# First norm: GpSimd adds up all sixteen blocks and squares, TensorE takes two products behind the third up chunk

## The chip, the core and the metric

The kernel runs on one core of a Trainium2 chip. A core has TensorE (matrix products), VectorE, ScalarE and GpSimd (elementwise work), SyncE (here: DMA issues), an SBUF of 128 partitions and the PSUM banks into which TensorE writes. The profile calls them PE, DVE, ACT, POOL and SP. The metric is the device time of one execution in microseconds; the lower the better.

## The reference, cut to what matters

One step of a decoder layer over 304 tokens: 16 meta tokens and 256 prompt tokens, and 8 samples with 4 tokens each. After the mixers (sparse attention and pooling) comes the part that the change is about:

```python
mix = jnp.einsum('bqm,md->bqd', jnp.concatenate([a, m], axis=-1), w_out)
x = layer_norm(DEEPNORM_ALPHA * x + mix, ln1_g, ln1_b)      # the first norm
f, conv_state = conv_ffn(x, conv_prefix, w_up, conv_w, conv_b, w_down)
x = layer_norm(DEEPNORM_ALPHA * x + f, ln2_g, ln2_b)        # the second norm

def layer_norm(x, g, b):
    mu = jnp.mean(xf, axis=-1, keepdims=True)
    var = jnp.mean(jnp.square(xf - mu), axis=-1, keepdims=True)
    return (xf - mu) * lax.rsqrt(var + LN_EPS) * g + b
```

All is float32, the model width is 2048, the up projection has 11264 columns.

## The kernel before, in words

Activations lie transposed: channels on the 128 partitions, tokens along the row. The width of 2048 is 16 blocks `z1[:, k]` of 128 channels, each 128x290 (the 290 late tokens). The mean over channels is therefore a sum over partitions and over the 16 blocks; a product with a matrix of ones (`ones`) sums over partitions and, with 128 columns, puts the sum on every partition.

Each weight matrix comes in chunks of 128x1024 (512 KB) into a ring of three. ScalarE makes the high part (`hi`, `w_hi`, L1191), VectorE the rest (`lo`, `w_lo`, L1628), and TensorE takes three products for each 128x128 piece (L534 to L536). A chunk is 24 of these, for four banks of `G`; a slab is the four banks that one group of output columns needs. The chunks are numbered: AO (74 to 89) is the attention half of the output projection, four slabs of four chunks; UP0 (90 on) the up projection, 22 slabs of eight chunks; then the down projection. The high part of a chunk needs the ring slot, that is the end of the third chunk before it on TensorE (`chunk_used`). A slab's first product needs VectorE or ScalarE to have emptied that bank (`g_free`).

The instruction order of each engine is written out by hand and engines wait on semaphores only. In the AO slabs VectorE's order is, chunk by chunk, one `lo` and then: subtract a shift from blocks not yet summed (`unshift_partial`, L2080) or from the first four (`unshift`, L2027), and at each slab's end four additions out of PSUM (L2130), which free the banks. ScalarE squares the finished blocks into `sq` (`first_squares`, L1448) and writes `y_hi`, their product with the norm's factor.

The first three up slabs work on `y_hi`/`y_lo`, the blocks before they are normed (mean and deviation are put in afterwards, `put_norm_in`, L2190 and L2194, with two extra columns in each product). VectorE writes `y_lo` (`scaled_low`, L2061); up chunk c waits for the `y_lo` of its two blocks. From the fourth up slab on the normed blocks `x_hi`/`x_lo` are used (`x1_scale` L2068, `x1_high` L1456, `x1_rest` L2073).

The sums of the first norm: VectorE adds blocks 0 to 8 into `ln_a[:, 1]` and squares 0 to 4 into `ln_a[:, 2]` (`add_up`, L2085, twelve additions). Behind the first up chunk TensorE multiplies 32 columns of ones with these and with the blocks and squares that are left, each in one of four quarters of the array (`first_sums`, L985, 8 + 12 products). ScalarE and VectorE copy the two banks of partial sums to SBUF (L1499, L2143), and behind the second up chunk two products with the full ones matrix sum the partials over partitions (`first_spread`, L993). ScalarE keeps the mean (L1502), VectorE squares it (L2146) and makes the variance (L2148), ScalarE takes the root (L1504), VectorE the reciprocal (L2152). With the mean GpSimd centres fifteen blocks (`centre`, L1116). Up to then GpSimd has only `conv_context(0)` to do (two small copies, L1139), for which it waits until the state of the convolution has landed.

The second norm works in another way and has its own GpSimd additions (`gather`, L1127 and L1131): eleven of blocks and eleven of squares, each waiting on a semaphore for the one before it. Ahead of them GpSimd adds 16 residual blocks (L1167).

Of the kernel before, what the change touches and what calls it, by code (L numbers as in the profile page):

```python
# [6 lines left out]
D = 2048  # L7
# [71 lines left out]
FIRST_GATHERED = (8, 4)  # L79
# [38 lines left out]
def layer(nc, xT, w_iq, w_ik, w_in, w_out, w_up, w_down, kT_cache, v_cache, ik_cache, pages,  # L118
# [90 lines left out]
    ln_a = put("ln_a", [128, 5, NQ], f32, r4 + KB * NW * 4)  # L209
    assert r4 + KB * NW * 4 + 5 * NQ * 4 <= r5 + 2 * (PAST + TS) * 4  # L210
# [45 lines left out]
    with ExitStack() as ctx:  # L256
# [274 lines left out]
        def _(pe):  # L531
# [443 lines left out]
            def first_sums():  # L975

                pe.wait_ge(g_free, 4 * SL_UP)
                for acc, src, ready, squares_done, bank in ((1, z1q, z_gathered, 0, 1), (2, sq, sq_gathered, KB, 2)):
                    pe.wait_ge(ready, 1)
                    if squares_done:  # L980
                        pe.wait_ge(squared, squares_done)
                    first = FIRST_GATHERED[acc - 1]
                    for k in range(first, 16):
                        q = 32 * (k % 4)
                        mm = pe.matmul(A[q:q + 32, bank, 0:NQ], ones[:, 0:32], ln_a[:, acc] if k == first else src[:, k, :],  # L985
                                       start=k < first + 4, stop=k >= 12)
                    mm.then_inc(part_mm, 1)

            def first_spread():

                for bank, part, kept in ((3, 3, part_a), (0, 4, part_b)):
                    pe.wait_ge(kept, 1)
                    pe.matmul(A[:, bank, 0:NQ], ones[:], ln_a[:, part, :], start=True, stop=True).then_inc(total_mm, 1)  # L993

            def sums(z, tmp, slab, round_):

                n = z.shape[2]
                pe.wait_ge(z_gathered, 1 + GATHERED)
                pe.wait_ge(sq_gathered, 1 + GATHERED)
# [19 lines left out]
            def totals():  # L1019
# [3 lines left out]
                for bank, part, kept in ((0, 3, part_a), (3, 4, part_b)):  # L1023
                    pe.wait_ge(kept, 2)
# [21 lines left out]
            for i in range(YS):  # L1046
                for c in range(8):
# [3 lines left out]
                    if i == 0 and c == 0:  # L1051
                        first_sums()
                    if i == 0 and c == 1:
                        first_spread()
# [21 lines left out]
        def _(pool):  # L1076
# [40 lines left out]

            def gather(z, tmp):

                for k in range(1, 12):  # L1120
# [24 lines left out]
            conv_context(0)  # L1145
            pool.wait_ge(y_low, KB + 1)
# [27 lines left out]
        def _(act):  # L1174
# [323 lines left out]
            act.wait_ge(part_mm, 1)  # L1498
            act.activation(ln_a[:, 3], A[:, 1, 0:NQ], ACT.Copy).then_inc(part_a, 1)  # L1499
# [876 lines left out]
```

## Time and profile before

| | us |
|---|---|
| median of 3 runs | 1306.37 |
| lowest and highest run | 1303.91, 1306.65 |
| the profiled execution | 1304.71 |
| its span | 1303.1 |
| TensorE busy | 1289.0 (99%) |
| VectorE busy | 789.4 (61%) |
| ScalarE busy | 598.4 (46%) |
| GpSimd busy | 189.3 (15%) |

Busy shares are means over the whole span. TensorE's matrix products are pipelined, so the time between two starts, not the length of one record, is what a product costs. The stretch that the change is about is 400 to 470 us; in it the granted clock of TensorE was 1.00 throughout. Shares of the whole span don't tell how full an engine is there.

### The profile page before, as it was taken

What the parts mean: (1) busy time and instruction counts of PE and PEld (TensorE: products, weight loads), DVE (VectorE), ACT (ScalarE), POOL (GpSimd) and SP (SyncE); (2) the same over time, 40 slices, a digit from 0 to 9 for tenths busy, and PEclk for the clock granted to TensorE, in tenths of its full rate; (3) what the DMA queues carried; (4) which work ended last, traced back from release to release, by engine and by line L of the source; (5) the groups of instructions that cost most, each with busy time, mean ns of one, the idle gap of its engine ahead of it and who ended that gap; (6) DMA issues with size and microseconds to landing.
All of it is one profiled execution on the core that took longest, in us unless ns stands there. A gap on an engine that the chain in (4) does not pass through costs nothing.

```text
span 1303.1 us, 25379 instructions
## 1 busy us (share of the span) xinstructions
PE 1289.0 (99%) x9672; PEld 1208.1 (93%) x9672; DVE 789.4 (61%) x1305; ACT 598.4 (46%) x976; POOL 189.3 (15%) x303
## 2 busy tenths in 40 slices
PE   9999999999999999999999999999999999999998
PEld 9988777776779999999999999999999999999997
DVE  5657877774446898755565566556555635443444
ACT  5443332344335576654554465455545433333433
POOL 4520000013310120110010001001100500120201
PEclk9999999999999999999999999999999999999999
DMA  9868899989976455555555555555555655555552
GB/s 271 243 199 312 306 382 360 291 315 389 388 263 220 145 162 163 161 171 169 164 152 173 165 158 171 169 162 161 169 170 164 187 166 165 170 163 165 163 175 89
DMA packets 101021, 271.39 MB, mean 208 GB/s; under 512 B 13370, under 2 KB 23939, under 8 KB 100771
## 3 DMA queue, kind: packets, MB, share of 16 engines
q1 hardware_dynamic: 85010, 221.74, 54.7%
q10 hardware_dynamic: 8464, 28.88, 6.7%
q0 software_dynamic: 7424, 19.15, 4.1%
q8 instruction: 76, 1.25, 0.4%
q14 instruction: 47, 0.38, 0.1%
HBM read 264.54 MB, written 5.18 MB: 207 GB/s over the span
## 4 chain that ended last, share of the span: by engine, by line
PE 92%; DMA 2%; ACT 2%; DVE 2%; issue 1%; SPq 1%; ACTq 0%; DVEq 0%
PE G L534 28%; PE G L535 28%; PE G L536 28%; PE A L708 2%; PE A L888 2%; DMA v_ring_x<-in_v_cache 1%; DMA raw<-in_w_iq 1%; DVE w_lo L1628 1%; ACT w_hi L1191 1%; PE A L808 1%; PE A L724 1%; ACT z L1478 0%; PE A L838 0%; DMA x_raw<-in_xT 0%; PE A L635 0%
## 5 line engine op out<-in xcount | busy, mean ns | idle before, releaser
L1628 DVE TENSOR_TENSOR w_lo<-raw,w_hi 128x1024 fp32r<-128x1024 f32 (+1 forms) x352 | 434.1, 1233 | 380.3 <-ACT w_hi L1191 379.2
L1191 ACT ACTIVATE w_hi<-raw 128x1024 fp32r<-128x1024 f32 (+1 forms) x352 | 371.7, 1056 | 489.0 <-PE G L536 450.2
L534 PE MATMUL G<-x_hi,w_hi 128*128 128x290 f32 (+1 forms) x1664 | 500.1, 301 | 1.6 <-ACT k_t L1325 0.9
L535 PE MATMUL G<-x_lo,w_hi 128*128 128x290 f32 (+1 forms) x1664 | 494.3, 297 | 0.0
L536 PE MATMUL G<-x_hi,w_lo 128*128 128x290 f32 (+1 forms) x1664 | 491.2, 295 | 0.0
L534 PEld LDWEIGHTS G<-x_hi,w_hi 128*128 128x128 f32 x1664 | 312.2, 188 | 10.6 <-issue 9.4
L535 PEld LDWEIGHTS G<-x_lo,w_hi 128*128 128x128 f32 x1664 | 313.9, 189 | 0.2
L536 PEld LDWEIGHTS G<-x_hi,w_lo 128*128 128x128 f32 x1664 | 312.1, 188 | 0.0
L536 PE MATMUL G<-h_hi,w_lo 128*128 128x288 f32 x704 | 208.7, 296 | 0.0
L534 PE MATMUL G<-h_hi,w_hi 128*128 128x288 f32 x704 | 208.2, 296 | 0.0
L535 PE MATMUL G<-h_lo,w_hi 128*128 128x288 f32 x704 | 205.2, 292 | 0.0
L535 PEld LDWEIGHTS G<-h_lo,w_hi 128*128 128x128 f32 x704 | 134.2, 191 | 0.1
L534 PEld LDWEIGHTS G<-h_hi,w_hi 128*128 128x128 f32 x704 | 132.3, 188 | 0.1
L536 PEld LDWEIGHTS G<-h_hi,w_lo 128*128 128x128 f32 x704 | 131.9, 187 | 0.0
L2173 DVE SCALAR_TENSOR_TENSOR conv<-u_ext,cp_sb,conv 128x304 f32<-128x304 f32 x176 | 90.1, 532 | 38.5 <-ACT conv L1548 35.3
L1162 POOL COPY c_state<-u_ext 128x36 f32<-128x36 f32 x44 | 13.3, 303 | 371.6 <-ACT u_ext L1534 329.0
L1139 POOL COPY u_ext<-c_state 128x32 f32<-128x32 f32 x44 | 37.6, 885 | 169.2 <-DVE conv L2173 123.0
L534 PE MATMUL G<-y_hi,w_hi 128*128 128x292 f32 x192 | 57.4, 299 | 0.0
L536 PE MATMUL G<-y_hi,w_lo 128*128 128x292 f32 x192 | 56.9, 296 | 0.0
L535 PE MATMUL G<-y_lo,w_hi 128*128 128x292 f32 x192 | 56.9, 296 | 0.0
L1548 ACT ACTIVATE conv<-u_ext,cp_sb 128x304 f32<-128x304 f32 x88 | 51.4, 635 | 0.0
L534 PE MATMUL G<-m_hi,w_hi 128*128 128x290 f32 x128 | 40.4, 316 | 0.0
(344 smaller groups left out, 1370.1 us busy)
## 6 DMA issues: line engine op xcount, KB each, us to landing
raw<-in_w_up SPq DMA_DIRECT2D x176, 512.0 KB, 3.6
raw<-in_w_down SPq DMA_DIRECT2D x88, 512.0 KB, 3.6
k_ring<-in_kT_cache SPq DMA_DIRECT2D x128, 256.0 KB, 4.8
raw<-in_w_in ACTq DMA_DIRECT2D x48, 512.0 KB, 5.1
raw<-in_w_out SPq DMA_DIRECT2D x32, 512.0 KB, 6.6
v_ring_x<-in_v_cache SPq DMA_DIRECT2D x32, 256.0 KB, 6.4
v_ring_x<-in_v_cache POOLq DMA_DIRECT2D x28, 256.0 KB, 6.9
v_ring_p<-in_v_cache SPq DMA_DIRECT2D x20, 256.0 KB, 6.0
```

What stands on the lines that cost most here:

```text
L534: pe.matmul(out, hi, xh, start=start, stop=False)
L535: pe.matmul(out, hi, xl, start=False, stop=False)
L536: return pe.matmul(out, lo, xh, start=False, stop=stop)
L708: mm = pe.matmul(A[32 * h:32 * h + 32, bank, :], q_pad[:, b, 2 * h:2 * h + 2, :], k_ring[:, slot:slot + UNIT, 128 * h:128 * h + 128], star ...
L724: mm = pe.matmul(A[:, 2 + e, 0:NQ], wp_sb[:, g, c, 128 * e:128 * e + 128], pooled[:, 2 * g + c, M0:T], start=c == 0, stop=c == 1)
L888: mm = pe.matmul(A[32 * i:32 * i + 32, 2, :], p_tok[:, b // 4, b % 4, UNIT * u + i, :], value_slot(w, i), start=u == 0, stop=u == 3)
L1139: pool.tensor_copy(dst[:, :, :, 0:2], src).then_inc(ctx_put, 1)
L1162: pool.tensor_copy(dst, src[:, :, :, 0:2]).then_inc(tail_put, 1)
L1191: act.activation(w_hi[:, c, 0:width], raw[:, c, 0:width], ACT.Copy).then_inc(hi_done, 1)
L1548: act.activation(conv[:, j, 0:UO], u_ext[:, j, 0:UO], ACT.Identity, scale=cp_sb[:, t, 0:1], bias=cp_sb[:, t, 3:4]).then_inc(conv_a, 1)
L1628: dve.tensor_tensor(w_lo[:, c, 0:width], raw[:, c, 0:width], w_hi[:, c, 0:width].bitcast(f32), ALU.subtract).then_inc(lo_done, 1)
L2173: return dve.scalar_tensor_tensor(out=conv[:, j, 0:UO], in0=u_ext[:, j, w:w + UO], scalar=cp_sb[:, t, w:w + 1], in1=conv[:, j, 0:UO], op0= ...
```

## The change

GpSimd takes all additions of the first norm: for the blocks 1 to 15 one addition into `ln_a[:, 1]` each, for the squares 1 to 15 one into `ln_a[:, 2]` each, in four groups (`first_gather`), behind `conv_context(0)`. VectorE's twelve additions, the twenty products against 32 columns, and the two copies of partial sums are gone. The two products with the full ones matrix now read `ln_a[:, 1]` and `ln_a[:, 2]` and stand behind the third up chunk. The scale factor is 1/D instead of 1/(32 D). The second norm's waits get other counts.

```diff
@@ tensor @@
             def first_sums():
 
                 pe.wait_ge(g_free, 4 * SL_UP)
-                for acc, src, ready, squares_done, bank in ((1, z1q, z_gathered, 0, 1), (2, sq, sq_gathered, KB, 2)):
-                    pe.wait_ge(ready, 1)
-                    if squares_done:
-                        pe.wait_ge(squared, squares_done)
-                    first = FIRST_GATHERED[acc - 1]
-                    for k in range(first, 16):
-                        q = 32 * (k % 4)
-                        mm = pe.matmul(A[q:q + 32, bank, 0:NQ], ones[:, 0:32], ln_a[:, acc] if k == first else src[:, k, :],
-                                       start=k < first + 4, stop=k >= 12)
-                    mm.then_inc(part_mm, 1)
-
-            def first_spread():
-
-                for bank, part, kept in ((3, 3, part_a), (0, 4, part_b)):
-                    pe.wait_ge(kept, 1)
+                for bank, part, ready in ((3, 1, z_gathered), (0, 2, sq_gathered)):
+                    pe.wait_ge(ready, KB - 1)
                     pe.matmul(A[:, bank, 0:NQ], ones[:], ln_a[:, part, :], start=True, stop=True).then_inc(total_mm, 1)
...
-                    if i == 0 and c == 0:
+                    if i == 0 and c == 2:
                         first_sums()
-                    if i == 0 and c == 1:
-                        first_spread()
@@ gpsimd @@
+            def first_gather(blocks):
+
+                for k in blocks:
+                    if k < 4:
+                        pool.wait_ge(shifted, k + 1)
+                    else:
+                        pool.wait_ge(g_free, 4 * SL_A + k + 1)
+                    if k > 1:
+                        pool.wait_ge(z_gathered, k - 1)
+                    pool.tensor_tensor(ln_a[:, 1], z1[:, 0, M0:T] if k == 1 else ln_a[:, 1], z1[:, k, M0:T],
+                                       ALU.add).then_inc(z_gathered, 1)
+                for k in blocks:
+                    pool.wait_ge(squared, k + 1)
+                    if k > 1:
+                        pool.wait_ge(sq_gathered, k - 1)
+                    pool.tensor_tensor(ln_a[:, 2], sq[:, 0] if k == 1 else ln_a[:, 2], sq[:, k], ALU.add).then_inc(sq_gathered, 1)
...
             conv_context(0)
+            for first, end in ((1, 4), (4, 8), (8, 12), (12, 16)):
+                first_gather(range(first, end))
             pool.wait_ge(y_low, KB + 1)
             centre(z1[:, :, M0:T], ln_a, CENTRE[0], 0)
@@ scalar @@
-            act.wait_ge(part_mm, 1)
-            act.activation(ln_a[:, 3], A[:, 1, 0:NQ], ACT.Copy).then_inc(part_a, 1)
             hi(UP0 + 4)
             act.wait_ge(total_mm, 1)
-            act.activation(ln_a[:, 0], A[:, 3, 0:NQ], ACT.Copy, scale=1.0 / (32 * D)).then_inc(mean_kept, 1)
+            act.activation(ln_a[:, 0], A[:, 3, 0:NQ], ACT.Copy, scale=1.0 / D).then_inc(mean_kept, 1)
@@ vector @@
-                if f == AO + 9:
-                    dve.wait_ge(shifted, 4)
-                    dve.wait_ge(g_free, 4 * SL_A + 8)
-                    add_up(z1q, 1, range(1, 5), z_gathered)
...
-                if f == AO + 12:
-                    dve.wait_ge(g_free, 4 * SL_A + 12)
-                    add_up(z1q, 1, range(5, 9), z_gathered)
-                if f == AO + 13:
-                    dve.wait_ge(squared, 8)
-                    add_up(sq, 2, range(1, 5), sq_gathered)
...
-            dve.wait_ge(part_mm, 2)
-            dve.tensor_copy(ln_a[:, 4], A[:, 2, 0:NQ]).then_inc(part_b, 1)
             lo(UP0 + 4)
```

VectorE's order from the second AO slab's end to the third's, before. `z_93` is the blocks, `ln_a` the shift (slot 0) or an accumulator, `G` the banks; L2130 is the addition out of PSUM, L2080 the subtraction of the shift, L2085 the additions.

```order
L2130 TENSOR_TENSOR z_93<-G,z_93 128x290 x4
L1628 TENSOR_TENSOR w_lo<-raw,w_hi 128x1024
L2080 TENSOR_TENSOR z_93<-z_93,ln_a 128x290 x4
L1628 TENSOR_TENSOR w_lo<-raw,w_hi 128x1024
L2085 TENSOR_TENSOR ln_a<-z_93 128x290
L2085 TENSOR_TENSOR ln_a<-ln_a,z_93 128x290 x3
L1628 TENSOR_TENSOR w_lo<-raw,w_hi 128x1024
L2080 TENSOR_TENSOR z_93<-z_93,ln_a 128x290 x4
L1628 TENSOR_TENSOR w_lo<-raw,w_hi 128x1024
L2130 TENSOR_TENSOR z_93<-G,z_93 128x290 x4
```

The same place now. Lines have other numbers: L1629 is `w_lo`, L2081 the subtraction, L2112 the addition out of PSUM.

```order
L2112 TENSOR_TENSOR z_93<-G,z_93 128x290 x4
L1629 TENSOR_TENSOR w_lo<-raw,w_hi 128x1024
L2081 TENSOR_TENSOR z_93<-z_93,ln_a 128x290 x4
L1629 TENSOR_TENSOR w_lo<-raw,w_hi 128x1024 x2
L2081 TENSOR_TENSOR z_93<-z_93,ln_a 128x290 x4
L1629 TENSOR_TENSOR w_lo<-raw,w_hi 128x1024
L2112 TENSOR_TENSOR z_93<-G,z_93 128x290 x4
```

Four additions are gone between the two groups of subtractions; all else stands in the same order. Behind it eight more additions are gone in the same way.

GpSimd's order between its first two small copies and the centring, before:

```order
L1139 COPY u_ext<-c_state 128x2x8x2 x2
L1116 TENSOR_TENSOR z_93<-z_93,ln_a 128x290 x15
L1162 COPY c_state<-u_ext 128x36 x2
```

And now, with L1140 for the copies, L1111 and L1117 for the additions of blocks and squares, L1100 for the centring:

```order
L1140 COPY u_ext<-c_state 128x2x8x2 x2
L1111 TENSOR_TENSOR ln_a<-z_93 128x290
L1111 TENSOR_TENSOR ln_a<-ln_a,z_93 128x290 x2
L1117 TENSOR_TENSOR ln_a<-sq 128x290
L1117 TENSOR_TENSOR ln_a<-ln_a,sq 128x290 x2
L1111 TENSOR_TENSOR ln_a<-ln_a,z_93 128x290 x4
L1117 TENSOR_TENSOR ln_a<-ln_a,sq 128x290 x4
L1111 TENSOR_TENSOR ln_a<-ln_a,z_93 128x290 x4
L1117 TENSOR_TENSOR ln_a<-ln_a,sq 128x290 x4
L1111 TENSOR_TENSOR ln_a<-ln_a,z_93 128x290 x4
L1117 TENSOR_TENSOR ln_a<-ln_a,sq 128x290 x4
L1100 TENSOR_TENSOR z_93<-z_93,ln_a 128x290 x15
```

Thirty additions are put in between, four for each group of blocks and then of squares (three in the first).

## Rows read from the trace of the kernel before

**Rows 1.** The page, parts 1 and 4: busy time, and the chain's shares

```profile
PE 1289.0 (99%) x9672; PEld 1208.1 (93%) x9672; DVE 789.4 (61%) x1305; ACT 598.4 (46%) x976; POOL 189.3 (15%) x303
...
PE 92%; DMA 2%; ACT 2%; DVE 2%; issue 1%; SPq 1%; ACTq 0%; DVEq 0%
```

**Rows 2.** Timeline of GpSimd, 400 to 485: start, length, instruction, [idle before]

```profile
414.43 1.44 POOL L1139 COPY u_ext<-c_state 128x32 f32<-128x32 f32 x2 [46.18 <-DMA c_state<-in_conv_ctx]
450.20 13.88 POOL L1116 TENSOR_TENSOR z<-z,ln_a 128x290 f32<-128x290 f32 x15 [34.33 <-ACT ln_a L1502]
```

**Rows 3.** Timeline of TensorE, 425.9 to 470

```profile
426.20 0.30 PE L534 MATMUL G<-a_hi,w_hi 128*128 128x290 f32 x1
...
439.19 0.30 PE L534 MATMUL G<-y_hi,w_hi 128*128 128x292 f32 x1
...
445.12 0.40 PE L534 MATMUL G<-y_hi,w_hi 128*128 128x292 f32 x1
...
448.43 0.65 PE L993 MATMUL A<-ln_a,ones 128*128 128x290 f32 x2
449.37 0.76 PE L993 MATMUL A<-ln_a,ones 128*128 128x290 f32 x2 [0.29 <-DVE ln_a L2143]
449.75 0.51 PE L534 MATMUL G<-y_hi,w_hi 128*128 128x292 f32 x1
...
469.29 0.37 PE L534 MATMUL G<-y_hi,w_hi 128*128 128x292 f32 x1
```

**Rows 4.** Timeline of VectorE, 415 to 470

```profile
415.71 1.58 DVE L2080 TENSOR_TENSOR z<-z,ln_a 128x290 f32<-128x290 f32 x4
...
424.28 1.23 DVE L1628 TENSOR_TENSOR w_lo<-raw,w_hi 128x1024 fp32r<-128x1024 f32 x1 [0.44 <-ACT w_hi L1191]
425.42 1.55 DVE L2130 TENSOR_TENSOR z<-G,z 128x290 f32<-128x290 f32 x4
...
438.41 1.55 DVE L2130 TENSOR_TENSOR z<-G,z 128x290 f32<-128x290 f32 x4
440.00 2.68 DVE L2061 SCALAR_TENSOR_TENSOR y_lo<-z,ln_sb,y_hi 128x290 fp32r<-128x290 f32 x6
...
444.28 1.81 DVE L2061 SCALAR_TENSOR_TENSOR y_lo<-z,ln_sb,y_hi 128x290 fp32r<-128x290 f32 x4
446.00 1.22 DVE L1628 TENSOR_TENSOR w_lo<-raw,w_hi 128x1024 fp32r<-128x1024 f32 x1
...
450.92 0.96 DVE L2146 TENSOR_TENSOR ln_a<-ln_a 128x290 f32<-128x290 f32 x1
...
468.64 1.78 DVE L2190 SCALAR_TENSOR_TENSOR conv<-ln_a,w_gb,G 128x290 f32<-128x290 f32 x4
```

**Rows 5.** Groups of instructions of VectorE, 415 to 447: busy, mean ns

```profile
L2085 DVE TENSOR_TENSOR ln_a<-ln_a,z 128x290 f32<-128x290 f32 x7 | 3.2, 461 | 0.2
```

**Rows 6.** Timeline of GpSimd, the residual additions and the second norm

```profile
1017.53 18.31 POOL L1167 TENSOR_TENSOR z<-x_hi,x_lo 128x288 f32<-128x288 f32 x16 [9.36 <-DVE h_lo L2214]
...
1119.58 0.82 POOL L1131 TENSOR_TENSOR ln_b<-ln_b 128x288 f32<-128x288 f32 x1
1120.35 1.80 POOL L1127 TENSOR_TENSOR ln_b<-ln_b,z 128x288 f32<-128x288 f32 x1
1122.10 0.81 POOL L1131 TENSOR_TENSOR ln_b<-ln_b 128x288 f32<-128x288 f32 x1
```

**Rows 7.** Timeline of VectorE beside and behind the residual additions

```profile
1021.59 1.89 DVE L1628 TENSOR_TENSOR w_lo<-raw,w_hi 128x1024 fp32r<-128x1024 f32 x1
...
1033.95 1.23 DVE L1628 TENSOR_TENSOR w_lo<-raw,w_hi 128x1024 fp32r<-128x1024 f32 x1 [1.38 <-ACT w_hi L1191]
```

**Rows 8.** Timeline of VectorE beside and behind the centring, narrow windows

```profile
456.18 0.74 DVE L2073 SCALAR_TENSOR_TENSOR x_lo<-z,ln_sb,x_hi 128x290 fp32r<-128x290 f32 x1 [0.18 <-ACT x_hi L1456]
...
462.56 0.95 DVE L2073 SCALAR_TENSOR_TENSOR x_lo<-z,ln_sb,x_hi 128x290 fp32r<-128x290 f32 x1
...
467.07 0.51 DVE L2073 SCALAR_TENSOR_TENSOR x_lo<-z,ln_sb,x_hi 128x290 fp32r<-128x290 f32 x1
```

**Rows 9.** Windows at the end: length, PE to POOL busy, granted clock, DMA, GB/s

```profile
1300.00:1304.00 4.00, 0.00 (x0) 0.00 (x0) 0.00 (x0) 0.00 (x0) 0.00 (x0) 0.50 0.47 168
```

More of the change, by code:

```diff
@@ L78 @@
 GATHERED = 11
-FIRST_GATHERED = (8, 4)
 YS = 3
@@ L208, in layer @@
     o_mix = put("o_mix", [128, 2, 128], f32, r5 + 8192)
-    ln_a = put("ln_a", [128, 5, NQ], f32, r4 + KB * NW * 4)
-    assert r4 + KB * NW * 4 + 5 * NQ * 4 <= r5 + 2 * (PAST + TS) * 4
+    ln_a = put("ln_a", [128, 3, NQ], f32, r4 + KB * NW * 4)
+    assert r4 + KB * NW * 4 + 3 * NQ * 4 <= r5 + 2 * (PAST + TS) * 4
     q_t = put("q_t", [128, NH, T])
@@ L997, in sums @@
                 n = z.shape[2]
-                pe.wait_ge(z_gathered, 1 + GATHERED)
-                pe.wait_ge(sq_gathered, 1 + GATHERED)
+                pe.wait_ge(z_gathered, KB - 1 + GATHERED)
+                pe.wait_ge(sq_gathered, KB - 1 + GATHERED)
                 pe.matmul(A[0:32, 1, 0:n], ones[:, 0:32], tmp[:, 1, :], start=True, stop=False)
@@ L1129, in gather @@
                     if k > 1:
-                        pool.wait_ge(sq_gathered, k)
+                        pool.wait_ge(sq_gathered, KB - 1 + k - 1)
                     pool.tensor_tensor(tmp[:, 2], tmp[:, 5] if k == 1 else tmp[:, 2], tmp[:, 5 + k % 4],
@@ L1459, in squares @@
                 if g:
-                    act.wait_ge(sq_gathered, 4 * g)
+                    act.wait_ge(sq_gathered, KB - 1 + 4 * g - 1)
                 for q in range(4):
@@ L2029, in second_norm @@
             def second_norm():
-                dve.wait_ge(part_mm, 3)
+                dve.wait_ge(part_mm, 1)
                 dve.transpose(ln_b[:, 3], A[:, 1, 0:NY]).then_inc(part_a, 1)
-                dve.wait_ge(part_mm, 4)
+                dve.wait_ge(part_mm, 2)
                 dve.transpose(ln_b[:, 4], A[:, 2, 0:NY]).then_inc(part_b, 1)
@@ L2080, in unshift_partial @@
                 dve.tensor_tensor(z1q[:, k], z1q[:, k], ln_a[:, 0], ALU.subtract).then_inc(prepared, 1)
-            def add_up(src, acc, blocks, done):
-                for k in blocks:
-                    ins = dve.tensor_tensor(ln_a[:, acc], src[:, 0] if k == 1 else ln_a[:, acc], src[:, k], ALU.add)
-                    if k == FIRST_GATHERED[acc - 1]:
-                        ins.then_inc(done, 1)
-                    else:
-                        then(ins)
             dve.wait_ge(g_free, 4 * SL_A)
@@ L2147, in _ @@
             dve.wait_ge(total_mm, 2)
-            dve.scalar_tensor_tensor(out=ln_a[:, 1], in0=A[:, 0, 0:NQ], scalar=1.0 / (32 * D), in1=ln_a[:, 1],
+            dve.scalar_tensor_tensor(out=ln_a[:, 1], in0=A[:, 0, 0:NQ], scalar=1.0 / D, in1=ln_a[:, 1],
                                      op0=ALU.mult, op1=ALU.subtract).then_inc(var_done, 1)
```

4 lines of the change are left out of this document (2 added, 2 removed).

## The prediction, made before the changed kernel had run

> **What bounds the kernel now.** I read the page first: TensorE works 1289.0 of 1303.1 us and 92% of the chain that ended last is TensorE [rows 1]. So a change elsewhere counts only where it makes TensorE wait, and a change on TensorE counts only if the instruction behind it is ready sooner. GpSimd's 189.3 us of work say that it has time, not when. For that I read the timeline of each engine around the first norm.
>
> GpSimd [rows 2]: after the two small copies that end at 415.87 it does nothing until 450.20. This is the hole into which the change puts its additions. TensorE [rows 3]: the fourth slab of the output projection starts at 426.20 and the first up slab at 439.19, so a slab of four chunks is 13.0 us and a chunk 3.25 us. The first up chunk ends at 439.19 + 3.25 = 442.45 and the second starts at 445.12: the partial sums between them take 2.7 us. The spread takes 448.43 to 449.75, 1.3 us, of which some 0.7 us is the wait for VectorE's copy. The second up slab starts at 469.29. VectorE [rows 4]: it is nearly as full as TensorE here, and it has two deadlines without slack. Its first addition out of a finished bank (L2130) ends at 425.42+0.46 = 425.88 where TensorE wants that bank at 426.20; the next ends at 438.87 for 439.19. Both times 0.3 us is left. At the end of the first up slab L2190 reads the first bank at 468.64 and frees it at about 469.1, and TensorE goes on at 469.29. So the path that sets the end passes through VectorE at three places, and whatever slows VectorE by more than 0.3 us is paid.
>
> **Part 1, what goes from TensorE.** Twenty products against 32 columns of ones leave (2.7 us), and the wait within the spread (0.7 of its 1.3 us) with the copies that caused it. The two full products stay: about 0.6 us. By TensorE alone this is a gain of 3.3 us.
>
> **Part 2, what goes from VectorE.** Twelve additions of 0.46 us [rows 5], 5.5 us, and a copy of as much. They stood between the subtractions of L2080 and w_lo's, in stretches that end in waits for ScalarE's w_hi (0.44 us of it at 424.28 [rows 4]). They are cover: none stood directly in front of a deadline. The four subtractions of L2080 and the w_lo before 425.42 stay where they were.
>
> **Part 3, what comes to GpSimd.** Thirty additions of 128x290. Rows of the same dependent addition in the second norm follow each other by 0.77 us when undisturbed (1119.58 to 1120.35) and by 1.75 us when a w_lo of VectorE falls in between [rows 6]. By itself that is 30 x 0.77 = 23.1 us from 415.87. Blocks 12 to 15 can't be added before about 438.9. The addition therefore seems to fit before the new place of the products.
>
> **Part 4, what these additions do to VectorE.** This is the term that I believe decides. In the residual additions (sixteen on GpSimd in 18.31 us) the w_lo that cost 1.23 us alone cost 1.89 us [rows 6, 7]. Within the first norm itself an x_lo that costs 0.51 us alone took 0.95 us while GpSimd centred the blocks, and the square of the mean 0.96 instead of 0.46 us [rows 8, 4]. So a VectorE operation with both inputs in SBUF waits for the running GpSimd addition: W = 0.44 us by the nearest shapes, 0.66 us by the longest case.  With both engines busy, GpSimd gets one operation after each of VectorE's, so every such operation pays. I take W = 0.55 us, halfway; both ends go into the range. Operations that read a bank of PSUM (L2130) pay nothing.
>
> The Trainium skill ("SBUF — State Buffer", "Who interferes with whom") says that VectorE with two SBUF inputs and GpSimd reading SBUF exclude each other from a shared read interface for a whole instruction. The rows agree in kind. By its letter W could be a whole addition of 0.8 us, and the sum below would be an estimated 11 us instead of 5.6.
>
> *(a) Fourth slab.* From 415.71 VectorE has, up to the bank's deadline, two groups of four subtractions (1.57 us a group) and three w_lo (1.14 us from start to start, 424.28 to 425.42): 6.6 us of its own. Before, slack and the additions filled the rest. Now eleven operations wait for 11 x 0.55 = 6.05 us. 415.71 + 6.6 + 6.05 = 428.3, the bank is free at 428.9, and TensorE is **2.7 us late** (W 0.44: 1.5; W 0.66: 3.9).
>
> *(b) First up slab.* Its deadline has one w_lo in front, ahead of which VectorE waited for ScalarE anyway: W - 0.3 = **0.2 us**.
>
> *(c) Third up chunk.* VectorE starts the low parts 0.8 us behind the slab's start (440.00 against 439.19). Before that chunk can run come six y_lo (0.43 us from start to start) and a w_lo: 2.6 + 1.1 + 7 x 0.55 = 7.6 us, so the chunk starts 8.4 us behind the slab's start, where TensorE would be after 6.5. That is a wait of 1.9 us. GpSimd is still adding then: its last eight additions start near 442, one in each gap. The chunk starts at 439.19 + 2.9 + 8.4 = 450.5; before, behind sums and spread, at 449.75. So up to here the removed products pay for most of (a) to (c), and TensorE is 0.7 us late.
>
> *(d) The chain of the mean.* Behind the w_lo of that chunk VectorE still has eight y_lo and two w_lo: 2 x (1.72 + 1.14) = 5.7 us, now unhindered, until 456.2. The products stand at 450.5 + 3.3 to 454.4, the mean at about 454.9, so the products aren't waited for; but with the mean GpSimd's centring starts and takes 0.5 us from the last w_lo. The square of the mean starts at 456.7 instead of 450.92: 5.8 us late. From there to L2190 the order of VectorE is unchanged and it was full: 468.64 + 5.8 + 0.45 = 474.9 against the 469.29 of before, **5.6 us late** in all. TensorE alone would be there at 450.5 + 6 x 3.25 + 0.6 = 470.6, so some 4 us of waiting show between the sixth chunk and the second slab.
>
> Behind 470 TensorE sets the pace with nothing left over, so what is lost stays lost.
>
> *Sum.* The profiled execution took 1304.7 us (span 1303.1): 1304.7 + 5.6 = 1310.3. It lies 1.7 us below the median of the runs; added to the median it is 1312.0. I say **1311**.
>
> The same sum with W = 0.44: (a) 1.5, (b) 0.1, the third chunk at 448.4, the square at 454.6, 3.5 us late: 1308.2. With W = 0.66: (a) 3.9, (b) 0.4, third chunk at 452.6, square at 458.8, 7.7 us late: 1312.4, or 1314.1 from the median.
>
> The copy removed on ScalarE and the other scale factor are nothing: only the spread waited for it, and that is in part 1. The changed semaphore counts of the second norm move no instruction. The first products of the fp32 sums now have one accumulator of sixteen blocks; the time of a product doesn't depend on it.
>
> **Rivals.**
> 1. *The products wait for GpSimd.* If its additions take 1.75 us each, as beside w_lo [rows 6], thirty of them end at 468 instead of near 450, 14 us after TensorE asks at 453.8. The mean would come 13 us later than I say, and the slabs at about +19 us. Against it: only one in three or four additions of VectorE's mix is a w_lo, the others hold up for 0.4 us. At 1.14 us a piece (the residual additions, 18.31 / 16) they end at 450.1, in time. A stretch of long TensorE waits brings its own risk: after its last product the granted clock falls to 0.50 [rows 9], the 1.2 GHz level, while here it was 1.00. With waits of 2.7 and 1.9 us in (a) and (c) I expect no fall; a chunk at 1.2 GHz would cost 3.3 us more. Taken together 1316 to 1324.
> 2. *Not slower: VectorE finds room.* Mechanism: W is small in the stretch before 426.20, since 5.5 us of additions are gone there and GpSimd's dependent additions leave a gap after each. Place: L2130 at 425.42. Price: if the eleven operations wait 0.25 us each (the x_lo at 456.18 took 0.74 instead of 0.51 [rows 8]), 2.8 us, then 415.71 + 6.6 + 2.8 = 425.1 and the deadline holds. The third chunk then starts at 445.7, the square of the mean at about 452, 1 us late: 1305.5. The point from which it turns is W = 0.3.
> 3. *Faster.* With no W at all TensorE is 3.3 us ahead in the third up chunk, but VectorE's low parts end at 449.4 and the mean comes at 450.0; the square moves from 450.92 to 450.0 and the second slab starts at 468.2: 1.1 us gained, 1303.6. For a gain of the whole 3.3 us VectorE's full stretch 453 to 469 would have to shrink too, for which no row speaks.
>
> **How the numbers follow.** A measurement of this kernel tells a difference of about 0.2%, 2.6 us, from none. My forecast (W 0.4 to 0.7) has 0.57, rival 1 0.13, rival 2 0.22, rival 3 0.08, of which half is a gain that could be measured. W at 0.41 gives +2.6, so a little of the forecast's case, 0.04, ends within 0.2%. Slower: 0.53 + 0.13, rounded 0.68; within: 0.26; faster: 0.06. The range takes in W from 0.25 on one side, 1305, and the first part of rival 1 on the other, 1318.
>
> **What would show it.** The w_lo and L2081's subtractions between 416 and 428 take 0.4 to 0.66 us more each; GpSimd's additions run from 416 to about 450 with a mean near 1.1 us; TensorE waits for VectorE at the start of the fourth slab (near 429), before the third up chunk, and from the sixth up chunk on. The two products wait for nothing. Wrong would be: VectorE's durations unchanged in that stretch; or the largest wait standing at the two products with GpSimd as its releaser.

## The result, and the profile after

The changed kernel takes 1312.32 us (median of 9 runs, 1310.44 to 1314.0). The kernel before, run beside it, takes 1306.37 us (9 runs, 1303.91 to 1309.81). The ratio is 1.0035 with a 95% interval of 1.0022 to 1.0049: it is slower, by 4.6 us as the ratio has it and by 5.95 us between the medians. The prediction was 1311 us with a range of 1305 to 1318. The profiled execution after has a span of 1309.5 us against 1303.1.

The page of the changed kernel, its first and fourth part:

```profile
PE 1288.3 (98%) x9632; PEld 1208.3 (92%) x9632; DVE 793.5 (61%) x1292; ACT 598.0 (46%) x975; POOL 220.2 (17%) x333
...
PE 90%; DVE 3%; DMA 2%; ACT 2%; issue 1%; SPq 1%; ACTq 0%; DVEq 0%
```

VectorE lost thirteen instructions and is busy 4.1 us longer [rows 1]. That line alone says that its operations have become longer. In the chain its share rises from 2% to 3%.

TensorE's timeline, 414 to 476 (start, length, instruction, idle before and its releaser):

```profile
430.12 0.37 PE L533 MATMUL G<-a_hi,w_hi 128*128 128x290 f32 x1 [2.83 <-DVE z L2112]
...
443.27 0.37 PE L533 MATMUL G<-y_hi,w_hi 128*128 128x292 f32 x1
...
451.92 0.37 PE L533 MATMUL G<-y_hi,w_hi 128*128 128x292 f32 x1 [2.00 <-DVE w_lo L1629]
...
456.73 1.14 PE L979 MATMUL A<-ln_a,ones 128*128 128x290 f32 x4
...
465.16 0.37 PE L533 MATMUL G<-y_hi,w_hi 128*128 128x292 f32 x1 [0.88 <-DVE w_lo L1629]
...
475.73 0.37 PE L533 MATMUL G<-y_hi,w_hi 128*128 128x292 f32 x1 [0.55 <-DVE conv L2170]
```

Where before no slab waited [rows 3], TensorE now waits at four places, each time for VectorE: the fourth output slab 2.83 us, the third up chunk 2.00, the sixth 0.88, the second up slab 0.55. The two products (L979) show no wait.

VectorE's timeline in the same stretch:

```profile
416.69 3.93 DVE L2081 TENSOR_TENSOR z<-z,ln_a 128x290 f32<-128x290 f32 x4
420.54 3.48 DVE L1629 TENSOR_TENSOR w_lo<-raw,w_hi 128x1024 fp32r<-128x1024 f32 x2
423.94 4.03 DVE L2081 TENSOR_TENSOR z<-z,ln_a 128x290 f32<-128x290 f32 x4
427.89 1.72 DVE L1629 TENSOR_TENSOR w_lo<-raw,w_hi 128x1024 fp32r<-128x1024 f32 x1
429.53 1.55 DVE L2112 TENSOR_TENSOR z<-G,z 128x290 f32<-128x290 f32 x4
...
444.26 5.88 DVE L2062 SCALAR_TENSOR_TENSOR y_lo<-z,ln_sb,y_hi 128x290 fp32r<-128x290 f32 x6
450.06 1.72 DVE L1629 TENSOR_TENSOR w_lo<-raw,w_hi 128x1024 fp32r<-128x1024 f32 x1
451.70 1.80 DVE L2062 SCALAR_TENSOR_TENSOR y_lo<-z,ln_sb,y_hi 128x290 fp32r<-128x290 f32 x4
...
457.87 0.46 DVE L2126 TENSOR_TENSOR ln_a<-ln_a 128x290 f32<-128x290 f32 x1 [0.37 <-ACT ln_a L1503]
```

The same four subtractions took 1.58 us before and 3.93 now, the six `y_lo` 2.68 and 5.88, a `w_lo` 1.23 and 1.72 [rows 4, 7]. The four additions out of a bank (L2112) still take 1.55. From 416.69 to the addition out of the bank at 429.53 no row has an idle time in front: VectorE is full with eleven stretched operations. Narrow windows show single operations of the two engines in this stretch:

```profile
424.83 0.85 POOL L1111 TENSOR_TENSOR ln_a<-ln_a,z 128x290 f32<-128x290 f32 x1
424.93 1.07 DVE L2081 TENSOR_TENSOR z<-z,ln_a 128x290 f32<-128x290 f32 x1
425.83 0.84 POOL L1111 TENSOR_TENSOR ln_a<-ln_a,z 128x290 f32<-128x290 f32 x1
425.93 1.06 DVE L2081 TENSOR_TENSOR z<-z,ln_a 128x290 f32<-128x290 f32 x1
```

GpSimd's addition starts 0.10 us before VectorE's subtraction and ends at 425.68; the subtraction, 0.45 us long by itself, ends only at 426.00. The next pair repeats it.

GpSimd's timeline:

```profile
414.87 0.82 POOL L1111 TENSOR_TENSOR ln_a<-z 128x290 f32<-128x290 f32 x1
...
421.14 5.54 POOL L1111 TENSOR_TENSOR ln_a<-ln_a,z 128x290 f32<-128x290 f32 x4
...
446.92 3.77 POOL L1117 TENSOR_TENSOR ln_a<-ln_a,sq 128x290 f32<-128x290 f32 x4
457.98 14.16 POOL L1100 TENSOR_TENSOR z<-z,ln_a 128x290 f32<-128x290 f32 x15 [7.28 <-ACT ln_a L1503]
```

The thirty additions fill the hole of [rows 2] from 414.87 to 450.69, but for 2.33 us in front of blocks 12 to 15. They end 6.0 us before the products start.

This trace already lies 0.94 us later where the third output slab starts, ahead of everything that the change touches (414.15 against 413.21). From here on traces are therefore compared by the length of stretches, above all from the start of the third output slab to that of the second up slab. It took 56.08 us before and takes 61.58 now: **5.50 us more**. With the 0.94 us ahead of it that is the whole difference of the two spans (6.4 us), so nothing is won back behind it. All stretches below are to be read against these two.

### The profile page after: what moved, and what is told of

Its sections match the earlier page's. It is cut to its first block, busy times and chain, and to the rows that moved or that the text cites. A ratio compares the mean times of both kernels' runs of the same rounds, so it can differ in the third digit from the quotient of the medians.

```text
span 1309.5 us, 25340 instructions
## 1 busy us (share of the span) xinstructions
PE 1288.3 (98%) x9632; PEld 1208.3 (92%) x9632; DVE 793.5 (61%) x1292; ACT 598.0 (46%) x975; POOL 220.2 (17%) x333
## 4 chain that ended last, share of the span: by engine, by line
PE 90%; DVE 3%; DMA 2%; ACT 2%; issue 1%; SPq 1%; ACTq 0%; DVEq 0%
PE G L533 28%; PE G L534 27%; PE G L535 27%; PE A L707 2%; PE A L887 2%; DVE w_lo L1629 1%; DMA v_ring_x<-in_v_cache 1%; DMA k_ring<-in_kT_cache 1%; ACT w_hi L1194 1%; DVE z L2081 1%; DVE y_lo L2062 1%; PE A L807 1%; PE A L723 0%; DMA raw<-in_w_iq 0%; ACT z L1481 0%
## 5 line engine op out<-in xcount | busy, mean ns | idle before, releaser
L1629 DVE TENSOR_TENSOR w_lo<-raw,w_hi 128x1024 fp32r<-128x1024 f32 (+1 forms) x352 | 436.3, 1240 | 381.6 <-ACT w_hi L1194 380.6
L1140 POOL COPY u_ext<-c_state 128x32 f32<-128x32 f32 x44 | 36.5, 861 | 168.8 <-DVE conv L2153 123.0
L533 PE MATMUL G<-a_hi,w_hi 128*128 128x290 f32 x128 | 38.4, 300 | 2.8 <-DVE z L2112 2.8
```

The lines of the kernel that those rows point to most:

```text
L533: pe.matmul(out, hi, xh, start=start, stop=False)
L1140: pool.tensor_copy(dst[:, :, :, 0:2], src).then_inc(ctx_put, 1)
L1629: dve.tensor_tensor(w_lo[:, c, 0:width], raw[:, c, 0:width], w_hi[:, c, 0:width].bitcast(f32), ALU.subtract).then_inc(lo_done, 1)
```

## The experiments

My theory: GpSimd's additions hold up every VectorE operation with two inputs in SBUF by about 0.55 us, wherever they lie, and VectorE is on the path at three deadlines. The rivals were that the products' new place costs the time, that GpSimd's mere business (not its reading) does, or that the time is lost once at one place. Ten kernels were run, five rounds each beside the kernel before (its median 1306.05 to 1307.35); the stretches come from the one profiled execution of each. For e2, e7 and e9 that execution is 2.0 to 4.2 us longer than the median of the kernel. In e2 and e7 the excess lies ahead of the stretch (the third output slab starts at 419.71 and 418.47, against 413.21 before); in e9 a part of it lies within, as told there.

| kernel | us | ratio to before, 95% interval | stretch, us |
|---|---|---|---|
| e1 narrow additions | 1304.84 | 0.9989 [0.9976, 1.0002] | 54.85 |
| e2 write only | 1305.64 | 0.9993 [0.9984, 1.0002] | 54.69 |
| e3 unused additions, before | 1319.62 | 1.0110 [1.0094, 1.0127] | 68.83 |
| e4 every other addition | 1306.69 | 1.0007 [0.9998, 1.0017] | 56.74 |
| e5 four subtractions moved | 1310.53 | 1.0030 [1.0016, 1.0044] | 60.06 |
| e6 additions start late | 1316.41 | 1.0072 [1.0049, 1.0096] | 65.84 |
| e7 idle products | 1313.57 | 1.0047 [1.0030, 1.0065] | 62.38 |
| e8 hybrid | 1307.81 | 1.0018 [1.0004, 1.0032] | 58.20 |
| e9 `w_lo` first | 1313.41 | 1.0046 [1.0033, 1.0060] | 64.34 |
| e10 one-input copies | 1310.40 | 1.0028 [1.0016, 1.0041] | 59.28 |

**e1, additions of one column.**

```diff
-  pool.tensor_tensor(ln_a[:, 1], z1[:, 0, M0:T] if k == 1 else ln_a[:, 1], z1[:, k, M0:T], ...)
+  w = NQ if k == 1 else 1
+  pool.tensor_tensor(ln_a[:, 1, 0:w], z1[:, 0, M0:T] if k == 1 else ln_a[:, 1, 0:w], z1[:, k, M0:M0 + w], ...)
```

The squares' additions were cut likewise.

> The changed kernel with 28 of GpSimd's 30 additions cut to one column (the first of the blocks and the first of the squares stay whole), so the sums leave out most of the blocks; order, waits and products stay. I measure from the start of the third output slab to the start of the second up slab: 56.1 us before, 61.6 us after the change. Theory (GpSimd's additions hold up VectorE): no hold-up is left, and VectorE's chain of the mean is 1 us earlier than before: 55.0 us, the whole time 1 us below the kernel before (ratio 0.999). Rival A (the later place of the two products makes the mean late): 59 us or more, ratio 1.002 to 1.004. Rival B (TensorE waits for GpSimd's sums) also gives 55, but then the trace of the changed kernel would have shown that wait.

Measured: 54.85 us. The waits at the fourth slab and at the third chunk are gone. With the products where the change puts them, the kernel is no slower than before, and VectorE reaches the square of the mean (451.93) without waiting for the mean: the place of the products costs nothing. What TensorE saves (3.3 us said) does not come out in full either. Its timeline has these rows:

```profile
459.23 0.37 PE L533 MATMUL G<-y_hi,w_hi 128*128 128x292 f32 x1 [0.89 <-DVE w_lo L1632]
...
469.98 0.37 PE L533 MATMUL G<-y_hi,w_hi 128*128 128x292 f32 x1 [0.72 <-DVE conv L2173]
```

At the fourth up chunk TensorE is 3.5 us ahead of the kernel before, but 1.6 us turn into waits for VectorE and some more into chunks that take up to 3.45 us, and the stretch is only 1.2 us shorter. This is the prediction's third rival as it would have been without a hold-up (1.1 us).

**e2, GpSimd as busy, but only writing.**

```diff
-  pool.tensor_tensor(ln_a[:, 1], ..., z1[:, k, M0:T], ALU.add).then_inc(z_gathered, 1)
+  pool.memset(ln_a[:, 1:4], 1.0).then_inc(z_gathered, 1)
```

> The changed kernel with each of the 30 additions replaced by a memset of 128x870 (about 0.8 us), which reads nothing; the sums are left out (the products read ones). GpSimd is as busy at the same places. Theory, that the hold-up is for reading SBUF: VectorE's w_lo, subtractions and y_lo keep 1.23, 0.45 and 0.52 us, the stretch takes 55 to 55.5 us, ratio 0.999. Rival C (any GpSimd instruction that touches SBUF holds up VectorE, as long as it lasts): the stretch stays at 61 to 62 us, ratio 1.0035.

Measured: 54.69 us. GpSimd, then VectorE in that stretch:

```profile
433.13 3.66 POOL L1111 MEMSET ln_a<- 128x870 f32 x4
```

```profile
422.21 1.56 DVE L2080 TENSOR_TENSOR z<-z,ln_a 128x290 f32<-128x290 f32 x4
...
446.50 2.68 DVE L2061 SCALAR_TENSOR_TENSOR y_lo<-z,ln_sb,y_hi 128x290 fp32r<-128x290 f32 x6
```

One GpSimd operation takes 0.92 us here, as long as an addition, and VectorE's durations are those of [rows 4]. Being busy does not hold VectorE up.

**e10, one input instead of two.** Each addition is a copy of two neighbouring blocks, 128x580.

```diff
-  pool.tensor_tensor(ln_a[:, 1], ..., z1[:, k, M0:T], ALU.add)...
+  pool.tensor_copy(ln_a[:, 1:3], z1[:, k - 1:k + 1, M0:T])...
```

> The changed kernel with each addition replaced by a copy of two blocks (128x580), one input and one output, so GpSimd reads through one input only; the sums are left out. Theory (any reading of SBUF by GpSimd holds up VectorE's operations with two SBUF inputs): VectorE's subtractions beside them take 0.8 to 1.1 us instead of 0.45, the fourth slab starts 1 to 4 us late by the length of a copy (a copy of 0.6 us: 2.5 us), stretch from the third output slab to the second up slab 58 to 62 us, ratio 1.002 to 1.004. Rival G (only GpSimd's second input is read through the shared interface): no hold-up, 54.7 to 55 us like the memsets, ratio 0.999.

Measured: 59.28 us, between, as the theory had it. VectorE:

```profile
418.49 3.45 DVE L2080 TENSOR_TENSOR z<-z,ln_a 128x290 f32<-128x290 f32 x4
...
444.51 4.93 DVE L2061 SCALAR_TENSOR_TENSOR y_lo<-z,ln_sb,y_hi 128x290 fp32r<-128x290 f32 x6
```

A subtraction is held up by 0.47 us (addition: 0.59), a `y_lo` by 0.38 (0.53). So one read input is enough. The copies are also shorter: 3.17 us for four beside short operations of VectorE (443.44 to 446.61), 0.79 each. How much of the difference is their length and how much the second input stays open.

**e3, the kernel before with thirty additions that nobody uses.**

```diff
+  for first, end in ((1, 4), (4, 8), (8, 12), (12, 16)):
+      first_gather(range(first, end))     # blocks into ln_a[:, 5], squares into ln_a[:, 6]
```

> The kernel before with 30 additions of 128x290 on GpSimd added, at the places and behind the waits of the changed kernel; nobody uses their result. Theory: VectorE now has its own twelve additions too, and each waits. Up to the fourth slab's bank 15 operations of 8.4 us own and 15 x 0.55 us of waiting: the slab starts about 6.5 us late; up to the first up slab 14 operations with some 2 us of slack, 5 us more; then y_lo as in the change, 1 to 2 us, hidden in part by the partial sums. Stretch 67 to 71 us, ratio 1.009 to 1.011. Rival A (what costs is the place of the products): stretch 56 us, ratio 1.000.

Measured: 68.83 us, 12.75 more than before. TensorE:

```profile
433.37 0.58 PE L534 MATMUL G<-a_hi,w_hi 128*128 128x290 f32 x1 [4.79 <-DVE z L2151]
...
462.81 0.90 PE L993 MATMUL A<-ln_a,ones 128*128 128x290 f32 x2 [3.59 <-DVE ln_a L2164]
```

The order, the products and VectorE's own additions are those of before; only work beside them was added. The cause is shown by this run with e2 and e10: GpSimd's reading costs VectorE, and VectorE's deadlines cost TensorE.

The total met my forecast, its terms did not. The fourth slab is 4.95 us late (I had said 6.5). At the first up slab, where I had 5 us more, TensorE waits for nothing; but the fourth slab is 2.95 us longer than before, because the granted clock is at its lower level in it:

```profile
434.00:438.00 4.00, 4.00 (x18) 0.50 0.74 225
```

It fell within the 4.79 us wait, and again just behind the 3.59. At that level the products of a chunk start 0.24 us apart in place of 0.135 (as in e7 below), so the 10.2 us that it lasted in all cost an estimated 4 of the 12.75 us. The waits make up 8.3: 4.95 and, at the second product with `ones`, 3.3 more than the 0.29 of before. The change itself costs 5.50 us with the same additions on GpSimd, with VectorE's additions and TensorE's twenty products gone.

**e4, every other addition narrow.** As e1 with `w = NQ if k % 2 else 1`.

> The changed kernel with the additions of even blocks and squares cut to one column, 16 whole additions stay (half of the sums are left out). Theory: up to the fourth slab seven whole GpSimd additions can hold up VectorE instead of all eleven of its operations being held up: 415.7 + 6.6 + 3.9 = 426.2, 0.7 us late; up to the third up chunk four instead of seven waits, 0.3 us late; the square of the mean about 1.2 us later than before. Stretch 57 us, ratio 1.0008. If the loss were proportional to the number of additions (no slack on VectorE): halfway between 55.0 and 61.6, 58.3 us, ratio 1.0017.

Measured: 56.74 us; the wait at the fourth slab is 0.18 us. Half the additions (14 of 30 are cut) leave 1.9 of the 6.7 us that lie between e1 and the change. The cost is not proportional: the first part of the hold-up is taken by slack, and only what exceeds it is paid. The slack is VectorE's waits for `w_hi`, which are longer where its additions are gone. In e1, without hold-up:

```profile
422.97 1.23 DVE L1632 TENSOR_TENSOR w_lo<-raw,w_hi 128x1024 fp32r<-128x1024 f32 x1 [2.04 <-ACT w_hi L1197]
```

In e4 1.02 us of that wait are left. Not all of the 1.9 us is VectorE's: TensorE waits 1.82 us at the sixth up chunk, the clock falls behind it for 3.4 us, and 0.56 of the 1.9 us arise from there on. My terms (0.7 us at the fourth slab, 0.3 at the third chunk) were too large; 0.34 us and no wait were measured.

**e5, four subtractions past the deadline.**

```diff
-  if f == AO + 10:
+  if f == AO + 12:
       for k in range(12, 16):
           unshift_partial(k)
```

> The changed kernel with VectorE's four subtractions from blocks 12 to 15 moved from in front of the third slab's deadline to two chunks later (behind the w_lo of the third chunk of the fourth slab), where VectorE waits for ScalarE 2.5 us at a time. All 30 additions stay. Theory: seven operations instead of eleven can be held up before the deadline, so the fourth slab starts in time (13.0 to 13.4 us behind the third instead of 16.0), the terms (c) and (d) stay as they are: stretch from the third output slab to the second up slab 58.5 to 59 us, ratio to the kernel before 1.002. Rival D (VectorE's work is conserved, the loss only moves on): 61.6 us, 1.0035 to 1.0045.

Measured: 60.06 us, more than I expected. The first part came as expected: the fourth slab starts 13.19 us behind the third, without a wait. But the subtractions, held up as before, now meet the next deadline:

```profile
443.95 0.37 PE L533 MATMUL G<-y_hi,w_hi 128*128 128x292 f32 x1 [1.12 <-DVE z L2112]
...
452.65 0.38 PE L533 MATMUL G<-y_hi,w_hi 128*128 128x292 f32 x1 [2.00 <-DVE w_lo L1629]
```

Of the 2.8 us taken away at the fourth slab 1.2 came back at the first up slab, and the third chunk's wait stayed. The result lies between my theory (58.5 to 59) and Rival D (61.6): a part of the loss does move on.

**e6, GpSimd starts behind the fourth slab's deadline.**

```diff
+  pool.wait_ge(g_free, 4 * SL_A + 12)
   for first, end in ((1, 4), (4, 8), (8, 12), (12, 16)):
       first_gather(range(first, end))
```

> The changed kernel with GpSimd's 30 additions held back until VectorE has emptied the banks of the third output slab (427 us). Theory: the hold-up before the fourth slab is gone (13.0 us between the slabs), but the additions, 0.96 us from start to start and 1 us more for each w_lo that comes between, end only at about 463; now TensorE waits for them at the two products, about 12 us, and the mean is that late: stretch 68 to 70 us, ratio 1.009 to 1.011. Rival D (only the amount of GpSimd's work beside VectorE's matters, not when it runs): 61 to 62 us, 1.004.

Measured: 65.84 us. The first deadline holds (12.99 us), then TensorE waits for GpSimd at the two products, the first rival of the prediction:

```profile
457.82 1.31 PE L979 MATMUL A<-ln_a,ones 128*128 128x290 f32 x2 [4.60 <-POOL ln_a L1111]
...
462.19 1.33 PE L979 MATMUL A<-ln_a,ones 128*128 128x290 f32 x2 [3.06 <-POOL ln_a L1117]
```

So neither of the two places tried is free: early the additions cost the fourth slab, late the products wait. I had expected 68 to 70 us with 12 us of waiting at the products; the additions ended about as expected (462.1 for 463), but the waits are 4.60 and 3.06 us. The granted clock is at 0.50 here from 455.44 to 465.69, so part of the loss is the slow clock: the fourth up chunk takes 4.7 us.

**e7, TensorE kept busy in the wait of the third chunk.** Ten products that nobody uses stand behind the second up chunk.

```diff
+  if i == 0 and c == 1:
+      keep_busy(10)
```

> The changed kernel with ten idle products of 128 columns on TensorE behind the second up chunk, where it waits 2.0 us for VectorE and where afterwards the granted clock fell to about half for 3.4 us. Theory: with the wait filled the clock stays at 1.00 and the third chunk takes 3.3 instead of 4.8 us, but VectorE is the one that is late, so the square of the mean starts as before: stretch 61.3 to 61.9 us, ratio 1.004. Rival E (the clock's fall is part of the loss): 1.5 us are won, stretch 60.0 us.

This run is about the clock. In the changed kernel the granted clock falls behind the wait of 2.00 us. Its windows (length, busy time of PE, PEld, DVE, ACT and POOL, then granted clock, DMA share, GB/s):

```profile
440.00:450.00 10.00, 9.92 (x73) 9.54 (x71) 9.96 (x14) 6.38 (x12) 6.81 (x9) 1.00 0.37 107
450.00:452.70 2.70, 0.78 (x6) 0.81 (x7) 2.70 (x5) 1.06 (x1) 0.69 (x1) 1.00 0.00 0
452.70:456.20 3.50, 3.50 (x17) 3.50 (x17) 3.50 (x7) 0.00 (x0) 0.00 (x0) 0.52 0.72 171
456.20:458.00 1.80, 1.80 (x12) 1.58 (x12) 1.43 (x3) 0.41 (x1) 0.02 (x1) 0.98 0.65 250
```

0.52 is about the 1.2 GHz level: the products start 0.24 us apart, 15 of them in 3.5 us where 26 would fit. The third chunk takes 4.8 us (451.92 to 456.73) instead of 3.25. In e7 it takes 3.3 us at a clock of 1.00, and the first up slab is 31.88 us long instead of 32.46. So the fall there costs about 0.6 us (32.46 - 31.88), not the 1.55 us by which the chunk is longer, because VectorE's chain behind it is nearly as late anyway: the square of the mean starts 14.00 us behind the slab's start in e7 and doesn't wait for the mean, against 14.60 in the change. My theory had the square unmoved and was wrong by these 0.6 us; Rival E (1.5 us) was too large. But in this run the clock fell at the other wait, of 2.88 us in front of the fourth slab:

```profile
433.00:435.00 2.00, 0.50 (x2) 0.53 (x3) 2.00 (x4) 0.00 (x0) 1.80 (x2) 0.84 0.10 10
435.00:437.00 2.00, 2.00 (x10) 2.00 (x9) 1.59 (x3) 0.00 (x0) 1.86 (x2) 0.50 0.78 250
```

That slab takes 14.47 us instead of 13.15, hence 62.38 in all, more than either forecast. So a slow clock in the fourth slab costs 1.3 us there, with the wait in front of it as long as in the change (2.88 against 2.83).

**e8, the hybrid: GpSimd adds twelve blocks, TensorE the last four.** The order of e5, 22 additions on GpSimd, and behind the second up chunk five full products for the blocks and five for the squares.

```diff
+  for k in range(12, 16):
+      mm = pe.matmul(A[:, bank, 0:NQ], ones[:], src[:, k, :], start=False, stop=k == 15)
```

> A version that tries to keep the gain: e5's order on VectorE; GpSimd adds up only blocks and squares 0 to 11 (22 additions, done before the first up slab), and TensorE adds blocks and squares 12 to 15 itself: five full products for each sum, accumulated in one bank, behind the second up chunk. No copies. Theory: no GpSimd addition runs beside the y_lo any more, term (a) is small by e5, the products take about 2.7 us and wait for nothing, and VectorE's chain of the mean starts where it did in the kernel before: stretch 55.3 to 56.3 us, ratio 0.999 to 1.000. Rival: if hold-ups before 440 us still cost, 57 us or more, ratio above 1.001.

Measured: 58.20 us. This was to be the version that beats both, and it isn't. TensorE:

```profile
440.65 0.37 PE L533 MATMUL G<-y_hi,w_hi 128*128 128x292 f32 x1 [1.19 <-DVE z L2117]
...
447.19 0.65 PE L981 MATMUL A<-ln_a,ones 128*128 128x290 f32 x2
447.67 2.12 PE L983 MATMUL A<-z,ones 128*128 128x290 f32 x8
```

One sum of five products takes 2.4 us (447.19 to 449.62), both 4.7 us: 0.47 us a product. I had expected 2.7 us for the ten, from the 0.13 us a product that the twenty against 32 columns cost [rows 3]. These stand side by side in four quarters of the array, and in the trace of before their records start four at a time, 0.25 us apart, two for each product; those of full products start one at a time, 0.24 us apart.

The 2.1 us over the kernel before are 1.5 at the first up slab (27.47 us behind the third output slab against 25.98) and 0.6 at the third up chunk, where ten full products take longer than sums and spread did. From there on both are equal (19.5 us). The first part is what the run's own rival said: hold-ups before 440 us still cost.

**e9, the third chunk's `w_lo` ahead of two `y_lo`.**

```diff
-  for k in range(4, 8):
+  for k in range(4, 6):
       scaled_low(k)
   lo(UP0 + 2)
-  for k in range(8, 12):
+  for k in range(6, 12):
       scaled_low(k)
```

> The changed kernel with the w_lo of the third up chunk put ahead of the y_lo of blocks 6 and 7 on VectorE (the third chunk needs only blocks 4 and 5). TensorE's wait of 2.0 us before the third chunk should shrink to 0.1 to 0.3 us. Theory (VectorE's chain up to the square of the mean sets the end, TensorE's wait at the third chunk is only where it shows first): VectorE has the same operations and the same hold-ups up to the square, so from the start of the first up slab to the second it stays at 32.2 to 33.0 us (32.46 in the changed kernel, 30.10 before the change), and the wait turns up at later chunks; ratio 1.003 to 1.005. Rival F (the wait at the third chunk is itself the loss): 2 us are won, 30.5 us from up slab to up slab.

Measured: 64.34 us. The wait at the third chunk is gone (6.59 us behind the slab's start) and nothing is gained: the first up slab takes 33.47 us, 1.0 more than in the change and more than the 33.0 of my forecast. A later chunk waits instead:

```profile
467.87 0.58 PE L533 MATMUL G<-y_hi,w_hi 128*128 128x292 f32 x1 [3.26 <-DVE w_lo L1629]
```

With it the clock falls:

```profile
466.00:470.00 4.00, 2.13 (x9) 0.57 0.28 77
470.00:474.00 4.00, 4.00 (x20) 0.58 0.56 184
```

Behind the wait of 3.13 us at the fourth slab it is 0.80 and 0.77 (430 to 438). VectorE is not later than in the change: the square of the mean starts 13.97 us behind the slab's start, as in e7 (14.00). What makes the slab longer lies behind the sixth chunk: from there to the second slab it is 12.23 us, 10.57 in the change, with 6.8 us at the lower clock. This is the slowest of the five runs (1315.42); by the medians e9 is 6.1 us over the kernel before and the change 5.95. The order of one piece thus wins nothing; the wait turns up at a later chunk, and a longer wait in one place can cost the clock.

No version ran faster than the kernel before with all of the work done; e1 and e2, which leave sums out, are 0.1% faster by their ratios, which is not clear of no difference.

## Why the prediction was right, step by step

- **The sum** was right: 5.6 us said, 5.50 measured, and the mechanism is shown by e2, e3 and e10. From the runs' medians it is 5.95 us. That it is right to 0.1 us is luck in part, by (d) and the clock below.
- **W** was taken as 0.55 us, halfway between rows of other shapes. It is 0.59 for a subtraction ((3.93 - 1.58) / 4), 0.53 for a `y_lo` ((5.88 - 2.68) / 6), 0.49 for a `w_lo`. Operations that read a bank pay nothing, as said. The Trainium skill ("SBUF — State Buffer", "Who interferes with whom") says that VectorE with two SBUF inputs and a GpSimd operation that reads SBUF exclude each other, and one that only writes does not. e2 (1.56 us for four subtractions, undisturbed), e3 and e10 agree. I had put its whole instruction at 0.8 us; 0.49 to 0.59 was measured. The pairs of rows above fit a subtraction that is held until the addition has ended: it ends 0.32 us behind it, where it takes 0.45 alone.
- **(a)** fourth slab: 2.7 us late said, 2.98 measured (430.12 - 414.15 - 12.99). The working holds too: the eleven operations take 12.84 us from start to start (416.69 to 429.53), in e1 without hold-up 9.55 with 2.90 of idle time. So 6.65 us are their own (6.6 said) and 6.19 hold-up (6.05 said); 2.90 of these vanish in the idle time, 0.3 in the slack at the bank, and the rest is what TensorE waits.
- **(b)** first up slab: 0.2 said, 0.16 measured (443.27 - 430.12 = 13.15 against 12.99).
- **(c)** third chunk: 8.4 us behind the slab's start said, 8.65 measured, wait 1.9 said, 2.00 shown. It starts 1.2 us later than before, once the 0.94 us of offset are taken off, where I said 0.7: the terms (a) and (c) are some 0.3 us larger each.
- **(d)** the square of the mean: 5.8 us late said, 6.01 measured (457.87 - 0.94 - 450.92). The way there was another. I had the centring start before VectorE's last `w_lo` and take 0.5 us from it; that `w_lo` took 1.21 us, unhindered, and VectorE waits 0.37 us for the mean behind it, because the third chunk ran at half clock and the products came 2 us later than I had put them. The square itself takes 0.46 us and not the 0.96 of [rows 4], since the centring starts only behind it (457.98): this 0.5 us is won back, and my sum had not counted it. L2170 then starts 5.50 us late, and not 5.8; I had taken 0.45 us from there to TensorE's next slab where it is 0.65, before and after, which hides most of the error.
- **The waits behind it** were said to be some 4 us and are 1.4 (0.88 and 0.55). The larger part of the rest was used up by the slow clock (1.55 us) and by the third chunk, which starts 0.5 us later than I had put it; both let TensorE come later to the same deadlines. What remains stands in chunks of up to 3.45 us. The second slab is set by VectorE either way.
- **The clock** is where I was wrong: "I expect no fall". It fell behind the 2.00 us wait and stayed at 0.50 for 3.4 us. Its price here, by e7, is about 0.6 us, where I had put 3.3 on a chunk at 1.2 GHz. The forecast of the sum held because VectorE's chain covers most of it, which I had not argued. Elsewhere it costs more: 1.3 us in the fourth slab of e7, about 1.7 behind the sixth chunk of e9.
- **GpSimd's own pace** was too fast in my working: I said 0.77 us for an undisturbed dependent addition. While VectorE is idle (2.55 us in front of 434.76) they start 0.96 us apart, by narrow windows:

```profile
433.02 0.81 POOL L1111 TENSOR_TENSOR ln_a<-ln_a,z 128x290 f32<-128x290 f32 x1
433.98 0.82 POOL L1111 TENSOR_TENSOR ln_a<-ln_a,z 128x290 f32<-128x290 f32 x1
```

  My 0.77 was misread: in [rows 6] L1131 and L1127 take turns on two accumulators, so that none waits for the addition right in front of it; in the change each does, and 0.14 us lie between two. Beside VectorE's short operations they keep this pace (eight in 7.49 us, 443.20 to 450.69). By the 1.14 us of the residual additions I had put their end near 450; it was 450.69, so nothing hung on it: the mean of the thirty, without the pause of 2.33 us, is 1.12 us.
- **Part 1** (3.3 us by TensorE alone) and **Part 2** (VectorE's additions as mere cover) are borne out by e1: TensorE is 3.5 us ahead at the fourth up chunk, VectorE waits 2.04 us for `w_hi` where four additions stood, and the gain is 1.2 us as in **Rival 3**.
- **Rival 1** did not occur in the change, and e6 shows it for a late start. **Rival 2** needed W below 0.3; e10, the nearest to that, has 0.38 to 0.47 and is still 3.2 us late.

## What to carry to other kernels

Moving elementwise work to an engine that the page shows idle is not free: GpSimd reading SBUF stretches every VectorE operation with two SBUF inputs beside it, here by 0.5 to 0.6 us each, so count those operations ahead of each deadline of VectorE and compare with its slack. A wait removed from one place at an engine that is full comes back, in part or in whole, at its next deadlines (e5, e9), and a gain on TensorE counts only as far as VectorE's chain allows (e1: 1.2 of 3.5 us). Look at the granted clock behind each new wait of TensorE: in e3 the slow clock is an estimated third of the loss. Price a product by how it shares the array, not by its bank: 0.13 us for one against 32 columns in a quarter, 0.47 for a full one.

## What the runs showed of the hardware that I had not expected

- While both engines are full they take turns one for one: four subtractions of VectorE take 3.93 us, 0.98 each, beside GpSimd additions that follow each other by 0.96 us when VectorE does not disturb them and by 1.00 in these pairs. VectorE's short operations cost GpSimd next to nothing (a `w_lo` makes an addition 1.6 to 1.8 us long), and GpSimd's cost VectorE more than double.
- The granted clock fell to 0.50 within or shortly behind waits of 1.82 us (e4, sixth chunk), 1.92 (e10, sixth chunk), 2.00 (third chunk, in the change and in e5), 2.88 (e7, fourth slab), 3.13 and 3.26 (e9), 3.59 and 4.79 (e3) and 4.60 (e6). It stayed at 1.00 behind 1.60 (e6), 1.52 (e10) and shorter ones, but also behind 1.81 (e7, sixth chunk) and 2.83 (the change, fourth slab). Waits of nearly the same length at the same place brought a fall in e7 and none in the change (2.88, 2.83), and a fall in e4 and none in e7 (1.82, 1.81). So the length of the wait alone does not tell; what does stays open.
